# Key and value stage of a decoder layer: norm gain spread over the partitions by TensorE, keys two tiles at a time, fixed accumulator banks

## What was changed

The gain is loaded as 16 rows of 128 values; VectorE splits it into three bf16 pieces whose sum is the f32 value, and TensorE spreads each row over the 128 partitions by matmuls with a broadcast column of the identity, adding the three pieces in PSUM; ScalarE copies the four banks to SBUF. Keys of tiles 0 and 1 are projected before values 0 and 1. From tile 9 on the transposes of two tiles stand together on odd tiles. Transposes use banks 0 to 3, keys 4 and 5, values 6 and 7. The indexer's key transposes stand two tiles later than the keys'. The orders of ScalarE and VectorE are rewritten to fit, and the angle tables are made between the first normalisations.

```diff
-        self.gbc_d = di("gbc", [128, D])
+        self.g16_d = di("g16", [16, 128])
@@ pe_tr
-            b, before = self.banks.take(("k", "tr", t, half), ((self.ACT, self.DVE)[half], "k", "hT", t))
+            b, before = self.banks.take(("k", "tr", t, half), ((self.ACT, self.DVE)[half], "k", "hT", t), t % 2 * 2 + half if t < 32 else None)
@@ pe_kv
+        self.pe_gain(e)
         self.pe_tr(e, 0)
-        for t in range(32):
-            if t + 1 < 32:
+        self.pe_tr(e, 1)
+        e.wait_ge(*self.WKV[0].at("k"))
+        e.wait_ge(*self.WKV[1].at("ik"))
+        for t in range(2):
+            self.pe_kproj(e, t)
+        e.wait_ge(*self.WKV[2].at("v"))
+        for t in range(2):
+            self.pe_vproj(e, t)
+        self.pe_tr(e, 2)
+        for t in range(2, 32):
+            if 5 <= t < 31 and (t < 9 or t % 2 == 1):
                 self.pe_tr(e, t + 1)
+            if 9 <= t < 31 and t % 2 == 1:
+                self.pe_tr(e, t + 2)
             if t % 4 == 3 and t >= 7:
                 self.pe_ktr(e, (t - 7) // 4)
...
+            if t % 4 == 1 and t >= 9:
+                self.pe_itr(e, (t - 9) // 4)
+            self.pe_kproj(e, t)
+            if t in (3, 4):
+                self.pe_tr(e, t + 1)
+            self.pe_vproj(e, t)
+            if t == 2:
+                self.pe_tr(e, 3)
+    # pe_kproj: bank=4 + t % 2; pe_vproj: bank=6 + t % 2; pe_ktr, pe_itr: bank 6 in this stage
@@ act_kv
-        e.dma_start(out=self.gain, in_=self.gbc_d).then_inc(self.GAIN.mark("k"), 16)
+        e.dma_start(out=self.g16[0:16, :], in_=self.g16_d).then_inc(self.GAIN.mark("k"), 16)
         e.wait_ge(*self.CONST.at("all"))
-        for t in range(2):
-            self.act_sq(e, t)
-            self.act_sd(e, t)
+        self.act_x(e, 0)
+        for b in range(4):
+            e.wait_ge(*self.PE.at("gain", b))
+            e.activation(out=self.gain[:, b * 512:(b + 1) * 512], in_=self.bank(self.banks.of(("gain", b))), func=AF.Copy).then_inc(self.ACT.mark("gain", b), 1)
+        self.act_x(e, 1)
         self.act_hT(e, 0)
...
+        self.act_hT(e, 1)
+        self.act_ksq(e, 0)
+        self.act_ksq(e, 1)
+        self.act_ksd(e, 0)
+        self.act_ksd(e, 1)
+        self.act_x(e, 2)
+        self.act_V(e, 0)
+        self.act_V(e, 1)
+        self.act_hT(e, 2)
+        self.act_x(e, 3)
...
+    def act_x(self, e, t):
+        self.act_sq(e, t)
+        self.act_sd(e, t)
@@ vector engine
+    def dve_gain(self, e):
+        e.wait_ge(*self.GAIN.at("k"))
+        rest = self.g16[0:16, :]
+        for j in range(3):
+            piece = self.g16b[j][0:16, :]
+            e.tensor_copy(out=piece, in_=rest).then_inc(self.DVE.mark("gpiece", j), 1)
+            if j < 2:
+                e.wait_ge(*self.DVE.at("gpiece", j))
+                e.tensor_tensor(out=self.g16r[j][0:16, :], in0=rest, in1=piece, op=ALU.subtract).then_inc(self.DVE.mark("grest", j), 1)
+                e.wait_ge(*self.DVE.at("grest", j))
+                rest = self.g16r[j][0:16, :]
+    def pe_gain(self, e):
+        e.wait_ge(*self.DVE.at("gpiece", 2))
+        for b in range(4):
+            bank, before = self.banks.take(("gain", b), (self.ACT, "gain", b), 4 + b)
+            for c in range(4):
+                pick = self.ident[0:16, 4 * b + c:4 * b + c + 1].to_broadcast([16, 128])
+                for j in range(3):
+                    m = e.matmul(self.bank(bank)[:, c * 128:(c + 1) * 128], lhsT=pick, rhs=self.g16b[j][0:16, :], start=(c == 0 and j == 0), stop=(c == 3 and j == 2), skip_group_check=True)
+            m.then_inc(self.PE.mark("gain", b), 1)
     def dve_kv(self, e):
+        self.dve_gain(e)
+        self.dve_trig(e)
+        self.dve_angle(e, 0)
         self.dve_xs(e, 0)
+        self.dve_angle(e, 1)
         self.dve_xs(e, 1)
         self.dve_hT(e, 0)
-        self.dve_trig(e)
+        self.dve_hT(e, 1)
+        self.dve_var(e, 0)
+        self.dve_var(e, 1)
+        self.dve_keys(e, 0)
+        self.dve_keys(e, 1)
+        self.dve_xs(e, 2)
+        self.dve_hT(e, 2)
...
```

More of the change, by code:

```diff
@@ L234, in plan @@
         self.identf = m.tile("identf", [128], F32)
+        self.g16 = m.tile("g16", [128], F32)
+        self.g16r = [m.tile(f"g16r{i}", [128], F32) for i in range(2)]
+        self.g16b = [m.tile(f"g16b{i}", [128], BF16) for i in range(3)]
         m.top = r_top + 16 * KB
@@ new lines, in pe_kv, with pe_kproj, pe_vproj @@
+            self.pe_vproj(e, t)
+            if t == 2:
+                self.pe_tr(e, 3)
+    def pe_kproj(self, e, t):
+        e.wait_ge(*self.ACT.at("k", "hT", t))
+        e.wait_ge(*self.DVE.at("k", "hT", t))
+        h = self.h_of(t)
+        n = 336 if self.own(t) else 320
+        self.pe_proj(e, ("k", "k", t), (self.DVE, "k", "ikn", t), lambda k: h[:, k, :], lambda k: self.wkv[:, k, 0:n], n=n, bank=4 + t % 2)
+    def pe_vproj(self, e, t):
+        h = self.h_of(t)
+        self.pe_proj(e, ("k", "v", t), (self.ACT, "k", "V", t), lambda k: h[:, k, :], lambda k: self.wkv[:, k, 336:592], n=256, bank=6 + t % 2)
@@ L478, in pe_ktr @@
     def pe_ktr(self, e, g):
-        b, before = self.banks.take(("k", "ktr", g), (self.DVE, "k", "kT", g))
+        b, before = self.banks.take(("k", "ktr", g), (self.DVE, "k", "kT", g), 6 if g < 7 else None)
         if before:
@@ L487, in pe_ktr, with pe_itr @@
         i.then_inc(self.PE.mark("k", "ktr", g), 1)
-        b, before = self.banks.take(("k", "itr", g), (self.ACT, "k", "ikT", g))
+    def pe_itr(self, e, g):
+        b, before = self.banks.take(("k", "itr", g), (self.ACT, "k", "ikT", g), 6 if g < 6 else None)
         if before:
@@ L517, in act_keys, with act_ksq @@
     def act_keys(self, e, t):
+        self.act_ksq(e, t)
+        self.act_V(e, t)
+    def act_ksq(self, e, t):
         ps = self.bank(self.banks.of(("k", "k", t)))
@@ L530, in act_keys, with act_V @@
             e.activation(out=self.qsq, in_=ps[:, h * 128:(h + 1) * 128], func=AF.Square, scale=float(128 ** -0.5), accum_out=ks[:, 2 + h:3 + h]).then_inc(self.ACT.mark("k", "ksq", t, h), 1)
+    def act_V(self, e, t):
         e.wait_ge(*self.PE.at("k", "v", t))
@@ L555, in act_kv @@
             e.activation(out=tab, in_=self.trig[3 + which], func=AF.Sin).then_inc(self.ACT.mark("k", "trig", which), 1)
[L556 to L561, removed]
-                self.act_hT(e, t + 1)
[L563 to L569, removed]
+        e.activation(out=self.bis[:, 8:9], in_=self.col(C_EPS), func=AF.Sqrt).then_inc(self.ACT.mark("k", "sqrt"), 1)
+        self.act_hT(e, 1)
[8 more added lines that the diff above has]
+        self.act_x(e, 3)
+        self.act_keys(e, 2)
+        self.act_ksd(e, 2)
+        self.act_x(e, 4)
+        self.act_hT(e, 3)
+        self.act_ksq(e, 3)
+        self.act_x(e, 5)
+        self.act_hT(e, 4)
+        self.act_V(e, 3)
+        self.act_ksd(e, 3)
+        self.act_x(e, 6)
+        self.act_hT(e, 5)
+        self.act_x(e, 7)
+        for t in range(5, 33):
+            self.act_keys(e, t - 1)
+            if t < 31 and (t < 9 or t % 2 == 1):
+                self.act_hT(e, t + 1)
+            if 9 <= t < 31 and t % 2 == 1:
+                self.act_hT(e, t + 2)
+            for u in (t + 3, t + 4):
+                if u < 32 and (u == t + 3 if t < 7 else t == 7 or u == t + 4):
+                    self.act_x(e, u)
+            self.act_ksd(e, t - 1)
+            if t % 4 == 1 and 9 <= t < 32:
+                self.act_ikT(e, (t - 9) // 4)
+    def act_x(self, e, t):
+        self.act_sq(e, t)
+        self.act_sd(e, t)
     def dve_trig(self, e):
-        ang, ki, kf = self.trig[0], self.trig_i, self.trig[2]
+        ang = self.trig[0]
         e.wait_ge(*self.POS.at("all"))
@@ L578, in dve_trig, with dve_angle @@
         e.wait_ge(*self.DVE.at("k", "tg", 0))
[L579 to L590, removed]
+    def dve_angle(self, e, which):
+        ang, ki, kf = self.trig[0], self.trig_i, self.trig[2]
+        rr = self.trig[3 + which]
+        if which == 1:
+            e.tensor_scalar(out=ang, in0=ang, scalar1=PI / 2, scalar2=None, op0=ALU.add).then_inc(self.DVE.mark("k", "tg", 1), 1)
+            e.wait_ge(*self.DVE.at("k", "tg", 1))
+        e.tensor_scalar(out=ki, in0=ang, scalar1=1.0 / (2 * PI), scalar2=None, op0=ALU.mult).then_inc(self.DVE.mark("k", "tg", 2 + which), 1)
+        e.wait_ge(*self.DVE.at("k", "tg", 2 + which))
+        e.tensor_copy(out=kf, in_=ki).then_inc(self.DVE.mark("k", "tg", 4 + which), 1)
+        e.wait_ge(*self.DVE.at("k", "tg", 4 + which))
+        e.scalar_tensor_tensor(out=rr, in0=kf, scalar=-2 * PI, in1=ang, op0=ALU.mult, op1=ALU.add).then_inc(self.DVE.mark("k", "tg", 6 + which), 1)
+        e.wait_ge(*self.DVE.at("k", "tg", 6 + which))
+        e.tensor_scalar(out=rr, in0=rr, scalar1=-PI, scalar2=PI, op0=ALU.max, op1=ALU.min).then_inc(self.DVE.mark("k", "ang", which), 1)
     def dve_xs(self, e, t):
@@ L597, in dve_xs @@
         if t == 0:
-            e.wait_ge(*self.GAIN.at("k"))
+            e.wait_ge(*self.ACT.at("gain", 3))
```

(44 more changed lines are left out.)

## The computation

```python
h = RMSNorm(x) * norm_gain                 # x (2, 4096, 2048) f32
proj = h @ w_in                            # columns split into branches, among them
k  = partial_rope(rms_norm(b_k))           # 2 heads x 128
v  = b_v                                   # 2 heads x 128
ik = partial_rope(layer_norm(i_k))         # 64, key of the indexer
iw = i_w                                   # 16 weights, for own rows only
# then: queries, top-k sparse attention, memory attention, gated MLP, merge,
# output projection, residual
```

## Where the time went without the edit

| | |
|---|---|
| median of 3 runs | 1720.66 us (1720.35 to 1727.36) |
| profiled execution | 1721.96 us; span of its slowest core 1720.4 us |
| spans of the cores | 1705.4 to 1720.4 us |
| busy share of the span | PE 95%, DVE 51%, ACT 53%, POOL 23% |
| granted TensorE clock, slowest core | 0.988 (others 0.990 to 0.996) |
| chain that ended last | PE 82%, DVE 6%, DMA 4%, issue 4%, ACT 3% |

### Profiler output for the unedited kernel

How to read it: one execution, slowest core, us unless ns; L and a number is a source line. 1 busy time by engine, 2 the same in 40 slices (tenths; PEclk the granted TensorE clock), 3 DMA queues, 4 the chain that set the end, 5 groups by cost and what they waited for, 6 DMA issues and landing times.

```text
span 1720.4 us, 31238 instructions; the slowest of 8 cores (1705.4 to 1720.4 us)
## 1 busy us (share of the span) xinstructions
PE 1635.2 (95%) x9916; PEld 823.3 (48%) x10080; DVE 885.1 (51%) x1397; ACT 909.5 (53%) x1825; POOL 391.6 (23%) x526
## 2 busy tenths in 40 slices
PE   2999999999999999999999899999999999999999
PEld 2777754444443434335356454444444444444444
DVE  3888634268996994999999202234311111121121
ACT  3888633688888988888888554935010100101000
POOL 0244564411110222001001110136322222222100
PEclk8999999999999999999999999999999999999999
DMA  9656975699824234242310866173686355484682
GB/s 215 215 197 204 214 120 98 109 146 147 116 33 54 34 50 57 50 74 39 58 27 8 120 129 76 27 109 47 99 122 94 49 83 94 74 160 98 126 189 78
DMA packets 181612, 173.69 MB, mean 101 GB/s; under 512 B 24272, under 2 KB 166864, under 8 KB 176848
## 3 DMA queue, kind: packets, MB, share of 16 engines
q0 software_dynamic: 130416, 94.87, 41.1%
q1 hardware_dynamic: 46144, 67.36, 13.3%
q10 hardware_dynamic: 4896, 9.46, 1.6%
HBM read 248.17 MB, written 18.35 MB: 155 GB/s over the span
## 4 chain that ended last, share of the span: by engine, by line
PE 82%; DVE 6%; DMA 4%; issue 4%; ACT 3%; POOL 1%; DVEq 0%; ACTq 0%; POOLq 0%; SPq 0%
PE ps L368 47%; PE ps L1071 14%; PE ps L1160 4%; PE ps L1273 4%; PE ps L1287 4%; PE ps L1271 3%; PE ps L1176 2%; DVE junkb L1247 2%; DVE xs L601 1%; PE ps L455 1%; DMA wkv<-w_in 1%; DMA wbr<-w_m 1%; DMA gate_rows<-zr 1%; ACT relu L1190 1%; DVE bis L1246 1%
## 5 line engine op out<-in xcount | busy, mean ns | idle before, releaser
L1247 DVE TENSOR_SCALAR_CACHE_REDUCE junkb<-S,bis 128x512 uint8<-128x512 f32 (+7 forms) x160 | 417.0, 2606 | 0.2 <-issue 0.2
L368 PE MATMUL ps<-hT,wl 128*128 128x512 bf16 x1506 | 347.0, 383 | 5.6 <-DMA wbr<-w_m 3.2
L1190 ACT ACTIVATE relu<-ps 128x512 bf16<-128x512 f32 x576 | 300.9, 604 | 60.2 <-PE ps L1160 59.3
L1071 PE MATMUL ps<-hT,wf 128*128 128x512 bf16 x1227 | 291.8, 381 | 7.2 <-issue 5.9
L368 PEld LDWEIGHTS ps<-hT,wl 128*128 128x128 bf16 x1536 | 151.0, 98 | 188.2 <-issue 11.2
L1859 ACT ACTIVATE sg<-ps 128x512 f32<-128x512 f32 x64 | 38.2, 597 | 336.1 <-PE ps L368 336.1
L1886 DVE TENSOR_TENSOR sg<-ps,sg 128x512 f32<-128x512 f32 x64 | 44.3, 692 | 285.1 <-PE ps L368 282.3
L1071 PEld LDWEIGHTS ps<-hT,wf 128*128 128x128 bf16 x1280 | 115.0, 98 | 149.4 <-issue 32.6
L1305 ACT ACTIVATE P<-ps 128x512 bf16<-128x512 f32 x288 | 161.6, 603 | 10.6 <-PE ps L1287 1.2
L1287 PEld LDWEIGHTS ps<-Vt,P 128*128 128x128 bf16 x1152 | 87.4, 98 | 63.8 <-issue 5.5
L368 PE MATMUL ps<-wl,mergedT 128*128 128x512 bf16 x502 | 111.6, 382 | 3.1 <-POOL mergedT L1816 2.6
(11 more groups left out here) (209 smaller groups left out, 2012.4 us busy)
## 6 DMA issues: line engine op xcount, KB each, us to landing
x<-xall SPq DMA_DIRECT2D x32, 1024.0 KB, 5.8
wl<-w_in POOLq DMA_DIRECT2D x14, 2048.0 KB, 20.7
wf<-w_in POOLq DMA_DIRECT2D x24, 1024.0 KB, 9.6
wq<-w_in POOLq DMA_DIRECT2D x4, 2048.0 KB, 23.7
wf<-w_mkv POOLq DMA_DIRECT2D x8, 1024.0 KB, 16.3
wl<-w_out POOLq DMA_DIRECT2D x4, 2048.0 KB, 19.1
xo<-xown SPq DMA_DIRECT2D x32, 256.0 KB, 8.1
y<-ot ACTq DMA_DIRECT2D x32, 256.0 KB, 4.3
```

Source lines behind the costliest of these rows:

```text
L368: i = e.matmul(self.bank(b)[:, 0:n], lhsT=lhs(k), rhs=rhs(k), start=(k == 0), stop=(k == kc - 1))
L1071: i = e.matmul(b, lhsT=w[:, k, wc:wc + 128], rhs=self.hT[:, k, hs], start=(k == 0), stop=(k == 15))
L1190: e.activation(out=self.relu_of(i, n)[:, sub, :], in_=self.bank(self.prod_bank(i, n, sub)), func=AF.Relu).then_inc(self.ACT.mark("relu", i ...
L1247: e.tensor_scalar(out=self.junkb[:, 0:nk], in0=Sv, scalar1=mid, scalar2=0.5 - TOPK, op0=ALU.is_ge, op1=ALU.add, accum_out=cnt).then_inc(DV ...
```

## Forecast, written ahead of the run

TensorE was taken to bound 60 to 200 us, waits on loads the first 60 us; 6 to 9 us at the start and 1 to 2 us later made about 9 us in all: 1711.5 us, range 1705 to 1719 us.

## Measured

New time over old: 1.0067, so slower.

The changed kernel is slower: 1740.55 us median against 1724.15 us of the kernel before on the same chips (7 runs each), ratio 1.0067, 95% interval 1.004 to 1.0095. That is about 11.5 us more (0.0067 x 1724), where I forecast 9 us less. Runs in which the cores of one die were held at a lower clock throughout are left out of the ratio; they are in the medians.

What follows compares the result with a forecast made beforehand.

Steps and rivals of the forecast that it cites:

- The gain load is worth some microseconds: First 60 us: without the 1 MB gain load, the weights and tile x2 should land about 4.7 us earlier.
- the first term of the sum: Start of the kernel: 1 MB less to load at 220 GB/s, about 4.7 us saved.
- The second term: Start of the kernel: gain passes through short matmuls and four ScalarE evictions before the first normalisation, about 2 us lost.
- 6 to 9 us net at the start: First 60 us: earlier weights and x2, tile 1's keys and values moved into the hole, less about 2 us; 6 to 9 us.
- Transposes of two tiles and fixed banks give slack: Key stage after the start: paired transposes and fixed banks take 1 to 2 us off the small waits.
- Later stages are bound by TensorE, so the gain should reach the end: After the key stage: TensorE bounds the stages on the whole, so about 9 us in all should reach the end.
- The strongest way to no gain: Start: gain chain delays tile 1, ScalarE's order then x2, other cores' weight loads set the pace; 1722 us, no separate chance.

## Looking back

### Why the prediction was wrong

The forecast was 1711.5 us in 1705 to 1719 us; the kernel took 1740.55 us, ratio 1.0067 (1.004 to 1.0095), about 11.5 us slower. The main cause is three costs that the change carries beside its saving, nearly 15 us together: the transposes of two tiles taken in pairs (6.2 us at the end of the key stage), ScalarE's new order in tiles 3 to 5 (3.6 us there), and the shifted turn of the accumulator banks, which makes the memory attention wait (4.5 us by the ratios). Against them, the rest of the change is 4.1 us ahead at the end of the key stage, after it has itself lost 5.8 us between tiles 4 and 12. With all three taken out and the rest of the change kept, the kernel took 1721.47 us against 1725.34 us, ratio 0.9982 (0.9969 to 0.9995).

- **The gain load is worth some microseconds: right, but the first term of the sum was too large.** I took 4.7 us off the landing of the weights (1 MB at 220 GB/s) and put 2 us on for the new chain. With the gain alone changed, the values of tile 0 start 2.3 us earlier (34.2 for 36.5 us, mean of the cores), half of the first term. The second term was real: on every core the first normalisation waited 1.8 to 3.2 us for the spread gain. It was hidden, because the constants that ScalarE waits for landed 4.2 us earlier too, so that the first normalisation began at 16.5 us and not at 18.6 us. In the code the weights' load waits for nothing in that chain, so that 4.7 less 2 comes near the 2.3 us is luck. The queries start 3.4 us earlier, ratio 0.9983 (0.9972 to 0.9995).

- **"6 to 9 us net at the start": missed.** When the keys of tile 4 start, the changed kernel is 0.6 us ahead (60.9 for 61.5 us), where the gain alone is 2.7 us ahead. The keys of tile 1 did move into the wait for the value weights, whose remainder is 1.7 us on core 3, and the transposes of tile 2 started at 40.1 us for 42.1 us, just outside the 36 to 40 us that I named. But ScalarE squares tiles 4 and 5, 2.4 us each with the root, exactly when the transposes of tiles 3 and 4 are to be evicted. TensorE waits 3.31 and 1.95 us, the first time followed by matmuls at the lower clock: the keys of tile 3 took 4.01 us there, and 2.33 us on seven of eight cores once the order was mended. I had read what the new order does to tile 2 and stopped there, two tiles short. With these two squares moved into ScalarE's idle time, the keys of tile 4 started at 56.7 us and the queries 3.6 us earlier (214.6 for 218.2 us).

- **"Transposes of two tiles and fixed banks give slack", 1 to 2 us: wrong for the first half, and the largest cost in the key stage.** The transposes ahead of each tile's keys were the slack: they covered the time in which VectorE drains the bank of the keys two tiles back, behind a normalisation of 2.4 us. In pairs, every even tile has none ahead and waits 0.66 and 1.2 us in turn. Four tiles take 22.20 us in pairs, 20.37 us one at a time with the same fixed banks, and 21.79 us before. With the pairs undone the key stage ended 6.2 us earlier, all of it won from tile 12 on. Fixed banks with single transposes, and the indexer's transposes apart from the keys', were indeed better than before, by 1.4 us per four tiles and 6.0 us from the keys of tile 12 to the queries.

- **A cost that I had at nothing: the new orders between tiles 4 and 12.** From the keys of tile 4 to those of tile 12 the changed kernel takes 49.5 us, the kernel before 43.7 us. These 5.8 us are nearly the whole lag at the end of the key stage (6.4 us), and no run removed them: with the transposes one at a time it is still 49.5 us, with all three costs out 50.3 us. In the last of these kernels core 3 shows three waits between 60 and 90 us (5.7 us, and 1.7 us of lower clock behind the last), two of them on VectorE's drain of the keys. Single transposes with fixed banks win that much back after tile 12; in pairs, at 22.2 us for four tiles against 21.8 us before, nothing comes back. Which line of the new orders makes them stays open.

- **"Later stages are bound by TensorE, so the gain should reach the end": wrong, and nothing in my forecast pointed there.** Banks that no code names are dealt in turn from one count, and the change took most of the key stage's takes out of it. At the memory attention the first logits therefore fell on banks 0 and 1, which VectorE was still draining, and not on 6 and 7. Two waits of 2.7 and 2.6 us on every core, where two of 1.0 us had been, and matmuls at a lower clock followed (5.6 us for 4.0 us for the 16 behind them, means of the cores). Setting the count back took the ratio from 1.0067 to 1.0041; the same shift put into the kernel before, one line, made it 1.0024 (1.0005 to 1.0042) times slower, with the same two waits.

- **The strongest way to no gain** that I named (the start's chain delays tile 1, then tile 2) had ScalarE's order in it, but at the wrong tile, and it ended level with the kernel before, at 1722 us. It would have been better as two rivals: an order that starves an eviction, and banks that collide.

The clock belongs to both waiting places, but it is no clean part of the sum. In the memory stage the granted clock was 0.50 right behind the first wait of 2.68 us; in the key stage it was 0.76 from 50 to 57 us, around the wait of 3.31 us. The Trainium skill, TensorE: Matmul & The Clock Gate, section "What's actually happening", has the array's clock gated between 1.2 and 2.4 GHz by how busy TensorE has been recently. The traces agree in direction only: with the long waits, seven of eight cores of the changed kernel ran the 16 matmuls of the memory stage slower than the full clock's 3.62 us, and four of eight of the kernel before with its turn shifted; with the two waits of 1.0 us, two of eight did in the kernel before and three of eight in the changed kernel with the turn set back.

For the collision of banks, the Trainium skill, PSUM — Partial Sum Buffer, section "Summary: rules for kernel authors", advises a different bank wherever TensorE runs while another engine reads. The memory stage is the case of this kernel: by its code its first logits wait until the bank is drained, 2.7 us, and 1.0 us for another cause when they get a free one.

What stays open: the two costs in the key stage were sized by landmarks of one profiled execution each, as means of eight cores, since the ratios of the single steps carry intervals of 0.2% and the slowest core changes between runs. Keys of tiles 0 and 1 ahead of the values were not run alone. How much of a lead in the key stage reaches the end is open too: with the three costs out, the lead of 4.1 us at the queries was 1.1 us at the first merge matmul of the one profiled execution, while the ratio stands for 3.1 us (0.9 to 5.3).

### What to carry to other kernels

Where buffers are dealt in turn from one count, a change in one stage re-deals every later one: print the bank of each later tile before and after, and look at those that meet a named bank. Work that seems to interrupt a stream, as a transpose between two projections, may be what hides a drain; before it is moved, ask what the matmul behind it waits for. When an in-order engine gets a new hand-written order, follow it until it is periodic again, and not only through the tile that was to gain.

### What the runs showed that I had not expected

A load's bytes were not worth their time at the mean rate: 1 MB less, in a stretch that moves 220 GB/s, brought the last weights 2.3 us earlier and not 4.7 us, while the small constants at the very start came 4.2 us earlier. And the clock fell behind short waits. Behind a single wait of 2.68 us the granted clock was 0.50 on core 7 of the changed kernel, and the four logits took 1.86 us for 1.02 us. In the kernel before, two waits of 1.04 and 1.00 us came ahead of 16 matmuls that took 3.62 us on six cores, but 5.28 and 4.82 us on the other two. One core's row is not enough to price the clock; the means of eight cores are 5.6 us against 4.0 us, beside 3.2 us by which the two waits grew.
